# Order of work in the first blocks of the mixer stage of a hybrid decoder layer

## The diff under test

- GpSimd issues the six w_in casts after its constants, and each of the first four after one row tile of block 0 has landed.
- Block 0's roots are computed for two tiles at a time; ScalarE squares all four tiles before it scales the first.
- The mask of the tables has a place of its own. VectorE builds one table per chunk in blocks 0 and 1, not two per chunk in block 0.
- The squares of blocks 1 and 2 run two at a time after the second and the third tanh of the block before.
- The roots for block 2 come after chunk 2 of block 1, not after chunk 1.
- The w_out cast is issued after GpSimd's work on block 0's pool groups, not before it; poolw no longer waits for VectorE's tables.
- The statistics matmul, the LayerNorm and the SiLU of block 0's convolution move from pass 1 (SiLU: between pass 2's tanh) into pass 2: the matmul behind chunk 1's, the LayerNorm between VectorE's chunks, the SiLU after the tanh and after the pool copies.

```diff
# tensor
+                    if b == 2 and c == 1:
+                        stat(0)
...
-                    if g == 7 and it >= 1:
+                    if g == 7 and it >= 2:
                         stat(it - 1)
# scalar
                 square("mix", t, xin[:, t, :])
-                if t:
-                    normed("mix", t - 1, xin[:, t - 1, :])
-                    load_next(1, t - 1)
-            normed("mix", 3, xin[:, 3, :])
-            load_next(1, 3)
+            for t in range(4):
+                normed("mix", t, xin[:, t, :])
+                load_next(1, t)
...
-                if it:
+                if it >= 2:
                     squares(it + 1)
                 for c in range(4):
                     tanh(it, c)
-                    if it >= 2 and c in (1, 2):
+                    if it >= 3 and c in (1, 2):
                         silu(it - 2, c - 1)
-                    if it == 0 and c == 2:
-                        squares(1)
+                    if it < 2 and c in (1, 2):
+                        squares(it + 1, 2 * c - 2, 2 * c)
+                if it == 2:
+                    silu(0, 0)
                 for g in range(4):
                     ...
                     upool(it, g)
+                if it == 2:
+                    silu(0, 1)
# vector
+            root("mix", 0, 2)
+            root("mix", 2, 2)
+            e.wait_ge(*d_gain.at(0))
             for i in range(4):
-                root("mix", i, 1)
-                ...
+                evict("mix", i, hT[:, 0, :, i * 128:(i + 1) * 128], V_GMIX)
+            e.wait_ge(*cst.at("mask"))
...
                     glu_out(it, c)
-                    if it == 0:
-                        table(8 + 2 * c)
-                        table(9 + 2 * c)
-                    if c == (1 if it else 2):
+                    if it < 2:
+                        table(8 + 4 * it + c)
+                    if c == (1 if it >= 2 else 2):
                         ...                        # root of the next block's four tiles
+                    if it == 2 and c in (1, 2):
+                        if c == 1:
+                            lnstat(0, 0)
+                            lnstat(0, 1)
+                        lnapply(0, c - 1)
...
-                    if it >= 1 and g == 7:
+                    if it >= 2 and g == 7:
                         lnstat(it - 1, 0)
...
-                if it >= 1:
+                if it >= 2:
                     lnstat(it - 1, 1)
                     lnapply(it - 1, 0)
                     lnapply(it - 1, 1)
# gpsimd
-            load_win(0)
...
-            for i in range(3, 6):
+            for i in range(6):
+                if i < 4:
+                    e.wait_ge(*d_xin[i].at(("mix", i)))
                 load_win(i)
...
-            e.wait_ge(*cwv.at("all"))
             e.wait_ge(*cwd.at("all"))
             e.dma_start(out=poolw[:], in_=dpoolw).then_inc(*d_pw.ev(0, 16))
-            e.wait_ge(*m_val.at((0, 3)))
-            e.dma_start(out=w_out[:], in_=dw_out).then_inc(*d_wout.ev(0, 16))
             for it in range(NB):
                 ...
                 tree(it)
+                if it == 0:
+                    e.dma_start(out=w_out[:], in_=dw_out).then_inc(*d_wout.ev(0, 16))
```

More of the change, by code:

```diff
@@ L110, in emit_program @@
         poolw = alloc([128, 4, 128], BF16, cur)
+        mask = alloc([128, 32], F32, cur)[:]
         ssb = alloc([128, 132], F32, cur)
@@ L135, in emit_program @@
         identf = tmp[:, 0, :, :].rearrange("p a b -> p (a b)")[:, 0:128]
-        mask = tmp[:, 1, 0, 0:32]
         lst = alloc([128, 4, 128], F32, o)
@@ L581, in load_xr, with squares @@
                     e.dma_start(out=xr[:, i, :], in_=mix_rows(dx, b, i)).then_inc(*d_xr[i].ev((b, i), 16))
-            def squares(b):
-                for i in range(4):
+            def squares(b, lo=0, hi=4):
+                for i in range(lo, hi):
                     t = b * 4 + i if b < NB else i
@@ L1068, in gpsimd @@
             e.tensor_copy(ident[:], identf).then_inc(*cst.ev("ident"))
-            load_win(1)
             e.memset(blk[:], 0.0).then_inc(*cst.ev("blk0"))
@@ L1074, in gpsimd @@
                 e.wait_ge(*cst.at(("blk", p) if p < 3 else "all"))
-            load_win(2)
             e.tensor_tensor(out=mask, in0=identf[:, 0:32], in1=identf[:, 32:64], op=ALU.add).then_inc(*cst.ev("m0"))
```

## The program it belongs to

```python
def conformer_conv_mixer(u, dw_w, dw_b, ln_g, ln_b):
    val, gate = jnp.split(u, 2, axis=-1)
    h = val * jax.nn.sigmoid(gate)
    h = causal_depthwise_conv(h, dw_w, dw_b)       # width 31, 512 channels
    h = layernorm(h, ln_g, ln_b)
    return jax.nn.silu(h)

def reference(x, mem, ...):
    h = rmsnorm(x, norm_mix_g[l])
    u = h @ w_in[l]                                # 1024 -> 1536
    y_conv = conformer_conv_mixer(u[..., :1024], ...)
    y_pool = pooling_mixer(u[..., 1024:], pool_w[l], pool_scale[l])   # trailing means over 2/4/8/16
    x = x + jnp.concatenate([y_conv, y_pool], axis=-1) @ w_out[l]
    x = x + memory_cross_attention(rmsnorm(x, ...), ...)
    x = x + conv_ffn(rmsnorm(x, ...), ...)
    return rmsnorm(x, norm_final_g)
```

## Where the time went without the edit

| | before |
|---|---|
| time, median of 3 | 1732.9 us (1729.35 to 1743.11) |
| the profiled execution, span of its slowest core | 1721.8 us |
| spans of the eight cores | 1690.0 to 1721.8 us |
| TensorE busy (matmuls) | 1606.7 us, 93% |
| VectorE, ScalarE, GpSimd busy | 70%, 48%, 32% |
| chain that ended last | PE 69%, DMA 14%, DVE 7%, issue 5%, ACT 3% |

### Profiler output for the unedited kernel

One profiled execution on the slowest core, in us unless ns is written; L12 is line 12 of the kernel. 1 busy time (PEld: TensorE's weight loads), 2 busy tenths in 40 slices (PEclk: granted clock), 3 DMA queues, 4 the chain that ended last, 5 costly groups with the idle time before them and its releaser, 6 DMA issues.

```text
span 1721.8 us, 30307 instructions; the slowest of 8 cores (1690.0 to 1721.8 us)
## 1 busy us (share of the span) xinstructions
PE 1606.7 (93%) x8528; PEld 769.7 (45%) x8528; DVE 1196.9 (70%) x2349; ACT 834.2 (48%) x1695; POOL 549.7 (32%) x804
## 2 busy tenths in 40 slices
PE   3679999999798999999999999999999999999997
PEld 1345544556343444444444444444444444444433
DVE  3465667676745767677977787778786877787754
ACT  2443555442446657666564454444544545544431
POOL 4666435556000000001433333333233333333320
PEclk9889999999899999999999999999999999999999
DMA  8558666768655889977554745655647456554411
GB/s 181 114 112 185 160 165 190 194 192 209 117 163 166 196 188 205 203 198 252 168 176 112 215 140 154 182 159 156 188 144 206 144 155 191 150 163 130 139 67 74
DMA packets 148197, 284.36 MB, mean 165 GB/s; under 512 B 79456, under 2 KB 89824, under 8 KB 147168
## 3 DMA queue, kind: packets, MB, share of 16 engines
q1 hardware_dynamic: 132288, 215.70, 42.3%
q0 software_dynamic: 5952, 31.07, 11.4%
q10 hardware_dynamic: 9792, 35.66, 6.9%
HBM read 239.77 MB, written 59.77 MB: 174 GB/s over the span
## 4 chain that ended last, share of the span: by engine, by line
PE 69%; DMA 14%; DVE 7%; issue 5%; ACT 3%; ACTq 1%; SPq 0%; DVEq 0%; POOLq 0%; POOL 0%
PE pmb L280 67%; DMA t<-x 8%; DMA x<-t 5%; DVE t L841 2%; PE pmb L327 1%; ACT t L493 1%; ACTq L581 1%; ACT t L527 1%; DVE t L702 1%; DVE t L700 0%; DVE t L803 0%; PE ptb L288 0%; DVE t L798 0%; DVE t L704 0%; PE ptb L399 0%
## 5 line engine op out<-in xcount | busy, mean ns | idle before, releaser
L280 PE MATMUL pmb<-t,t 128*128 128x512 bf16 x6816 | 1509.1, 383 | 41.7 <-DVE t L803 7.4
L280 PEld LDWEIGHTS pmb<-t,t 128*128 128x128 bf16 x6816 | 668.2, 99 | 854.0 <-issue 83.8
L841 DVE SCALAR_TENSOR_TENSOR t<-pmb,t,t 128x511 f32<-128x511 f32 x352 | 262.1, 745 | 102.6 <-POOL t L1046 81.3
L559 ACT ACTIVATE t<-pmb,t 128x512 f32<-128x512 f32 x352 | 274.8, 784 | 76.4 <-PE pmb L280 76.0
L1054 POOL TENSOR_TENSOR t<-t 128x512 bf16<-128x512 f32 x176 | 231.4, 1315 | 196.3 <-ACT t L565 145.7
L844 DVE SCALAR_TENSOR_TENSOR t<-pmb,t,t 128x510 f32<-128x510 f32 x352 | 263.5, 749 | 36.7
L482 ACT ACTIVATE t<-t 128x1024 bf16<-128x1024 f32 x132 | 139.4, 1056 | 228.3 <-DVE t L803 172.7
L1046 POOL TENSOR_TENSOR t<-t,t 128x2 f32<-128x2 f32 x264 | 68.4, 259 | 440.1 <-ACT t L559 381.6
L803 DVE TENSOR_TENSOR t<-pmb,t 128x512 f32<-128x512 f32 x192 | 128.5, 686 | 99.7 <-PE pmb L280 82.7
L565 ACT ACTIVATE t<-t 128x512 f32<-128x512 f32 x176 | 110.5, 628 | 71.6 <-DVE t L844 71.4
L558 ACT COPY t<-pmb 128x2 f32<-128x2 f32 x264 | 41.4, 157 | 172.4 <-PE pmb L280 172.2
(11 more groups left out here) (84 smaller groups left out, 948.9 us busy)
## 6 DMA issues: line engine op xcount, KB each, us to landing
t<-wub SPq DMA_DIRECT2D x176, 512.0 KB, 4.2
t<-x SPq DMA_DIRECT2D x92, 512.0 KB, 5.6
t<-x ACTq DMA_DIRECT2D x64, 512.0 KB, 10.6
x<-t SPq DMA_DIRECT2D x60, 512.0 KB, 6.6
out<-t SPq DMA_DIRECT2D x32, 512.0 KB, 5.0
wub<-w_up POOLq DMA_DIRECT2D x22, 512.0 KB, 8.5
t<-w_down POOLq DMA_DIRECT2D x11, 512.0 KB, 8.3
t<-t SPq DMA_DIRECT2D x128, 34.0 KB, 7.6
```

The costliest lines, as they stand in the source:

```text
L280: ins = e.matmul(out, lhsT=l, rhs=r, start=(i == 0), stop=(i == n - 1))
L559: e.activation(out=aGV[n % NA][:, xi, :], in_=bk[:], func=AF.Identity, scale=vcol(V_FW + ch * 3 + 2), bias=vcol(V_FB + ch)).then_inc(*fa.e ...
L841: e.scalar_tensor_tensor(out=a[:, 1:512], in0=bk[:, 0:511], scalar=vcol(V_FW + ch * 3 + 1), in1=a[:, 1:512], op0=ALU.mult, op1=ALU.add).th ...
```

## Forecast, written ahead of the run

TensorE (93% busy) was taken as the limit over most of the span, so an earlier start should end the kernel sooner: -13, -8, -8 and +3 sum to -26 us, giving 1707 us, range 1694 to 1724.

## Measured

The edit cost 0.99% of the run time.

| | before | after |
|---|---|---|
| time, median of 17 | 1735.2 us | 1751.4 us |
| ratio to before | | 1.0099, 95% interval 1.0077 to 1.0122 |
| the profiled execution, span of its slowest core | 1721.8 us | 1753.6 us |
| spans of the eight cores | 1690.0 to 1721.8 us | 1712.9 to 1753.6 us |

The kernel became 1% slower, where 1.5% faster was forecast. The two profiled executions are 31.8 us apart in their slowest core, about twice the 16.3 us of the medians, so the traces are used for where the time went and the ratios for how much. A part of the 31.8 us is the clock: in the profiled execution after, cores 6 and 7 had a mean granted clock of 0.964 and 0.959 (the six others 0.970 to 0.980), and core 7 is the slowest; before, all eight had 0.979 to 0.985.

The account below looks back on a forecast made before the run.

Parts of the forecast that it names:

- The start: Before the mixer runs full: w_in behind block 0's rows ends the norm some 8 us sooner, block 1's transposes come 13 us sooner.
- Block 2's rows without the w_out cast: Loads of block 2's rows: 17.41 us beside the w_out cast, about 9 us without it, a gain of 8 us.
- The wait of 8.3 us before block 0's statistics: TensorE's wait for the reduction before block 0's statistics was to go, a gain of 8 us.
- the term of +3 us: Blocks 2 and 3: LayerNorm work between block 2's chunks and the w_out cast in block 3's row loads cost 3 us.
- The strongest way to the other side: w_in paces block 0 until 50 us, the w_out cast stops ScalarE at block 3's squares, LayerNorm holds TensorE's banks: 1738 us.
- The rival that fell: Experiment's theory, not in the prediction: lower clock after TensorE's idle time makes part of the loss; filler gives about 1.004.

## Review

### Why the prediction was wrong

**The start (first rows 8 us sooner, block 1's transposes 13 us sooner): right in direction, a little too large, with one premise wrong.** The first rows landed after 12.69 us instead of 21.34 us (13 us was the estimate), and block 1's transposes started 10.2 us sooner. The prediction's own step, from 57.6 to 43 us, is 14.6 us and was entered as 13. It took block 1's rows as landed; they were not: the w_in casts, now behind the first rows, ran beside them, the third tile took 17.49 us and is on the chain.

**Block 2's rows without the w_out cast (8 us more): half.** The rows landed in 4.9 to 5.4 us each, sooner than the 9 us that were assumed (the last took 17.41 us before), but the lead only grew from 10.2 us to 14.9 us. In the changed kernel this stretch of the chain runs through GpSimd's pool work of block 0, which ScalarE's pool copies of block 1 wait for, and not through the rows.

**The wait of 8.3 us before block 0's statistics (8 us): right as a wait, worth nothing as time.** It fell to 0.8 us. But with the statistics, LayerNorm and SiLU put back and the wait at 8.4 us again, the kernel took 0.9931 of the time before, and not more than the changed kernel's 1.0099. The wait had fallen into time in which the next rows were awaited.

**The step that failed is the term of +3 us for what stands against it: the w_out cast in the loads of block 3's rows, and the LayerNorm between the chunks of block 2.** It measured three waits on every core: 15.0 to 17.3 us for block 2's tanh, 8.4 to 9.1 us ahead of block 3's transposes, and 11.1 to 15.0 us for the shuffle of block 0's output. They made the lead of 14.9 us at block 2 into a lag of 15.4 us at block 4, 30.3 us lost where the prediction had 8 us of gain and 3 us of price. The kernel before had shown what a cast of this size does to rows beside it, 17.41 us for block 2's rows, and the prediction used that number for the gain and not for the price: the collision was moved from block 2's rows to block 3's, where it lasts longer (29.3 us median to landing, 35.2 us at most on core 7), as four w_up casts queue there too, and where ScalarE has the squares ahead of the tanh.

**The main cause of the measured outcome** is thus two things in block 2, each shown alone and both together: the w_out cast beside block 3's rows, and block 0's LayerNorm and SiLU moved so late that the shuffle of its output is waited for. With the w_out cast issued one block later, and nothing else, the rows landed in 5.2 us, the tanh was no longer waited for and the ratio went from 1.0099 to 0.9991. With the second half of block 0's SiLU ahead of the pool copies, and nothing else, the wait for the shuffle was gone and the ratio was 1.0026. With both it was 0.9894 (0.9832 to 0.9956): the 1% loss is gone as soon as they are undone. With the cast left where the change put it, and the whole move of block 0's statistics, LayerNorm and SiLU undone, it was 0.9931 (0.9901 to 0.9960), so the move alone is enough for the loss while the cast stands there: late rows cost less when the LayerNorm is done by the time they land. The prediction did not have the second at all. It followed VectorE's LayerNorm and not what hangs on it: the SiLU stood behind the pool copies, the 16 small transfers behind the SiLU, and the output projection behind those.

**The strongest way to the other side** named the right route for the first half (the cast stops ScalarE at block 3's squares, which stand ahead of the first tanh) and gave 1738 us; the kernel took 1751.4 us. Its other part, w_in pacing block 0 until 50 us, did not come: block 0's 72 matmuls of gates, values and first pool group ran from 25.55 to 42.97 us (core 7). The prediction gave 4% to slower by over 1%, and 22% to within 1%, where both its 1738 us and the measured ratio lie. So a route that was seen entered the sum with 3 us, though its price could have been worked out from the 17.41 us.

**The rival that fell:** TensorE's clock. From 140 to 180 us all cores of the changed kernel were at 0.70 to 0.82 (before: 0.89 to 1.00). Transposes that nothing reads, put into the three waits, made this 0.88 to 1.00, and the ratio stayed (1.0088, 1.0057 to 1.0120; a gain of a few tenths of a per cent would not be seen). Cores 6 and 7 were besides at 0.76 to 0.81 from 180 to 300 us. Such a pair is no mark of this change: of 24 executions of the kernel before 21 had a core at a mean clock of 0.970 or less, against 0.979 to 0.985 in the profiled one.

**What stays open:** from block 4 to block 7 the changed kernel loses 13 us more against the profiled execution of the kernel before. VectorE waits longer there for the residual rows, on core 0 for 20.5 us in 9 waits between 190 and 385 us where it was 2.6 us in one, and TensorE waits 10.5 us for VectorE's additions (0.5 us before). With the transposes in the waits the first was 16.7 us, and the loss from block 4 to block 7 was 7 us, so the clock may have a part in it. The loss need not be the change's alone: the kernel with the cast one block later loses 17 us over the same blocks at a ratio of 0.9991, and even the one with both edits loses 7 us. Why rows that are shifted as a whole collide more was not isolated. How much of the 1% gain with both edits is the order of work is open as well: its three executions had no core at a low clock, and the three of the kernel before without one took 1721.2 to 1732.8 us, against 1717.5 to 1721.7 us. Also not told apart is whether the LayerNorm's move does anything once the cast is out of the way: with the cast one block later and the LayerNorm and SiLU put back the ratio was 0.9879 (0.9832 to 0.9926), with the cast one block later, the moved LayerNorm and the early SiLU 0.9894.

### What to carry to other kernels

A large transfer that is moved away from one load lands on another: price it there with the number that it cost here, and ask what stands behind that load in its consumer's order. When a computation is moved later, follow it to its last reader, through the engine's program order and the transfers, and not only to the end of the part that is moved. A wait that precedes another, longer wait on the same path gives back nothing when it is removed.

### What the runs showed of the hardware

- Four row tiles of 0.5 MB landed in 5.2 us (median) beside four casts of w_up, and in 29.3 us with the cast of w_out (4 MB read, 2 MB written) in the same queue as well.
- TensorE's granted clock can stay below full speed while the engine is busy. On core 6 it was 0.81 from 260 to 300 us with 40.00 of 40 us busy, 0.81 as well in the two stretches before, and 0.70 in the one with 25.61 us busy. Its two levels are 1.2 and 2.4 GHz, 0.50 and 1.00 in these rows. From 160 to 170 us core 6 was at 0.50, with 0.38 of 10 us busy. The Trainium skill, "TensorE: Matmul & The Clock Gate", section "What's actually happening", says that the gate goes by how busy TensorE has been of late. The fall to 0.50 agrees with that. The 0.81 is another matter: it is the same in each of the twelve windows of 10 us from 180 to 300 us, with 8.35 to 10.00 us busy, so it is held and is neither of the two levels. Six of the eight cores of the same execution, with the same waits, were at 1.00 from 180 to 220 us. What holds two neighbouring cores there no run here isolates.
- 480 filler transposes in the waits put the clock between 140 and 180 us at 0.88 to 1.00 on the eight cores, where it was 0.70 to 0.82 without them, and the kernel was no faster.
